# Gated-delta branch: the second triangular factor is updated by its own products instead of a transposition, and several small steps move to another place or engine

### What is the reference?

```python
def gdn_scan(q, k, v, log_a, beta, S0):
    ...
    def step(S, xs):
        q_, k_, v_, g_, b_ = xs
        gam = jnp.cumsum(g_, axis=-1)
        L = jnp.exp(jnp.where(incl, gam[..., :, None] - gam[..., None, :], -jnp.inf))
        kb = k_ * b_[..., None]
        A = jnp.where(strict, jnp.einsum('bhtd,bhsd->bhts', kb, k_) * L, 0.0)
        rhs = jnp.concatenate([v_ * b_[..., None], kb * jnp.exp(gam)[..., None]], axis=-1)
        X = lax.linalg.triangular_solve(A + eye, rhs, left_side=True, lower=True, unit_diagonal=True)
        u, w = X[..., :GDN_DV], X[..., GDN_DV:]
        v_new = u - jnp.einsum('bhtd,bhdv->bhtv', w, S)
        attn = jnp.einsum('bhtd,bhsd->bhts', q_, k_) * L
        ...

# in token_mixer: a depthwise convolution of width 4 over q, k, v ahead of the scan
ucat = jnp.concatenate([conv_buf, u], axis=1)
conv = sum(cw[j] * ucat[:, j:j + T] for j in range(4))
conv_buf_new = ucat[:, T:]
```

### What does the change do?

Six things are changed. In each of levels 1 to 4 the transposition of Ui on TensorE and its copy to T (VectorE) are left out; instead the matmul of `gPU` with `gT` is made in both orders, the second into bank 6, and VectorE subtracts that from T. The transpositions of the scaled q move from slot 1 to slot 0, beside those of q and k, with their waits; q's and k's copies and those of the scaled q on ScalarE then stand together in slot 0, behind one semaphore step. At slot 2 the wait for the scaled q's copies stands one matmul earlier. The copies of the convolution weights `gcw` move from ScalarE to VectorE. GpSimd's load of the convolution cache for pair n+2 moves from between levels 3 and 4 of pair n to behind the own work of pair n+1.

```diff
--- before.py
+++ after.py
@@ -714,25 +714,23 @@
                 if s == 0:
                     pe.wait_ge(sg["g_tokqk"], EARLIER + n + 1)
                     pe.wait_ge(sg["g_ors"], n)
-                    for bank, src in ((R[7], gtq), (R[4], gtk)):
+                    for bank, src in ((R[7], lambda a: gtq[:, a]), (R[4], lambda a: gtk[:, a]),
+                                      (R[6], lambda a: gqp[:, a, 0]), (R[5], lambda a: gqp[:, a, 1])):
+                        if bank is R[6]:
+                            pe.wait_ge(sg["g_qp"], n + 1)
+                            pe.wait_ge(sg["g_tail_out"], n + 1)
+                        if bank is R[5]:
+                            pe.wait_ge(sg["g_tokv"], EARLIER + n + 1)
                         for a in range(3):
-                            last = turn(bank[:, a * P:(a + 1) * P], src[:, a], ident[:, :])
-                    last.then_inc(sg["g_qk_turned"], 1)
-                if s == 1:
-                    pe.wait_ge(sg["g_qp"], n + 1)
-                    pe.wait_ge(sg["g_tail_out"], n + 1)
-                    pe.wait_ge(sg["g_tokv"], EARLIER + n + 1)
-                    for e, bank in enumerate((R[6], R[5])):
-                        for a in range(3):
-                            last = turn(bank[:, a * P:(a + 1) * P], gqp[:, a, e], ident[:, :])
+                            last = turn(bank[:, a * P:(a + 1) * P], src(a), ident[:, :])
                     last.then_inc(sg["g_qk_turned"], 1)
                 if s == 2:
 
                     pe.wait_ge(sg["g_gr"], EARLIER + n + 1)
                     for a in range(2):
-                        mm(R[2 + a][:, 0:2 * P], m_incl[:, :], gGR[:, a, 0].rearrange("p e s -> p (e s)"), start=True, stop=True)
                         if a == 1:
                             pe.wait_ge(sg["g_qpt"], EARLIER + n + 1)
+                        mm(R[2 + a][:, 0:2 * P], m_incl[:, :], gGR[:, a, 0].rearrange("p e s -> p (e s)"), start=True, stop=True)
                         mm(R[2 + a][:, 2 * P:4 * P], m_str[:, :], gGR[:, a, 1].rearrange("p e s -> p (e s)"), start=True, stop=True)
                     mm(R[5][0:NS, 0:64], smask[:, :], gGRs[:, 0].rearrange("p e s -> p (e s)"), start=True, stop=True)
                     mm(R[5][0:NS, 64:128], m_str_s[:, :], gGRs[:, 1].rearrange("p e s -> p (e s)"), start=True,
@@ -762,10 +760,6 @@
                         pe.wait_ge(sg["g_u1"], EARLIER + n + 1)
                     else:
                         pe.wait_ge(sg["g_unew"], 5 * n + l - 1)
-                    if l > 1:
-                        pe.wait_ge(sg["g_qkm"], EARLIER + n + 1)
-                        for p in range(4):
-                            turn(R[6][:, p * P:(p + 1) * P], gUi[:, p, :], ident[:, :])
                     for p in range(4):
                         last = mm(R[3][:, p * P:(p + 1) * P], glev[:, l % 2, p, :], gUi[:, p, :], start=True, stop=True)
                     if l == 1:
@@ -782,6 +776,9 @@
                         pe.wait_ge(sg["g_tnew"], 4 * n + l - 1)
                     for p in range(4):
                         last = mm(R[2][:, p * P:(p + 1) * P], gT[:, p, :], gPU[:, p, :], start=True, stop=True)
+                    if l < 5:
+                        for p in range(4):
+                            last = mm(R[6][:, p * P:(p + 1) * P], gPU[:, p, :], gT[:, p, :], start=True, stop=True)
                     if l == 1:
                         for e in range(2):
                             last = mm(R[4][0:NS, e * NS:(e + 1) * NS], gTs[:, e, :], gPUs[:, e, :], start=True, stop=True)
@@ -1142,13 +1139,6 @@
 
 
             def delta_own(at, s, j):
-                if s == 5:
-                    act.wait_ge(sg["g_tap"], 4 * j)
-                    for k, (first, mul, size) in enumerate(((0, 1, 1), (GJ, 1, 1), (2 * GJ, 2, 2))):
-                        src = taps[:, :, first + j * mul:first + j * mul + size] if isinstance(j, int) else \
-                            taps[:, :, bass.ds(first + j * mul, size)]
-                        last = f(gcw[:, k:k + size, :].rearrange("p b a -> p a b"), src, ACT.Copy)
-                    last.then_inc(sg["g_cw"], 1)
                 if s in (8, 16, 24, 32):
                     k = s // 8 - 1
                     slab_done(at, k)
@@ -1205,11 +1195,9 @@
 
             def delta_prev(s, n, slot):
                 if s == 0:
-                    act.wait_ge(sg["g_qk_turned"], 2 * n + 1)
+                    act.wait_ge(sg["g_qk_turned"], n + 1)
                     f(gqT[:, :], R[7][:, 0:T], ACT.Copy)
                     f(gkT[:, :], R[4][:, 0:T], ACT.Copy).then_inc(sg["g_qkt"], 1)
-                if s == 1:
-                    act.wait_ge(sg["g_qk_turned"], 2 * n + 2)
                     for e in range(2):
                         bank = (R[6], R[5])[e]
                         f(gqpT[:, e, :], bank[:, 0:TP], ACT.Copy)
@@ -1697,6 +1685,11 @@
 
             def delta_own(at, s, j):
                 if s == 5:
+                    for k, (first, mul, size) in enumerate(((0, 1, 1), (GJ, 1, 1), (2 * GJ, 2, 2))):
+                        src = taps[:, :, first + j * mul:first + j * mul + size] if isinstance(j, int) else \
+                            taps[:, :, bass.ds(first + j * mul, size)]
+                        last = copy(gcw[:, k:k + size, :].rearrange("p b a -> p a b"), src)
+                    last.then_inc(sg["g_cw"], 1)
                     dve.wait_ge(sg["g_halo_turned"], j + 1)
                     copy(sample_of(gU[:, :, :], 0)[:, :, :, 0:3], R[7][:, :].rearrange("p (c r) -> p c r", c=4)[:, :, 0:24].rearrange("p c (b s) -> p c b s", s=3)
                          ).then_inc(sg["g_halo"], 1)
@@ -1734,7 +1727,7 @@
                 if s == 44:
                     dve.wait_ge(sg["g_rs"], EARLIER + j + 1)
                     dve.wait_ge(sg["g_sc"], EARLIER + j + 1)
-                    dve.wait_ge(sg["g_qk_turned"], 2 * j)
+                    dve.wait_ge(sg["g_qk_turned"], j)
                     for a in range(3):
                         m, bank = (P if a < 2 else NS), (R[2], R[3], R[5])[a]
                         ts(gtq[0:m, a, :], bank[0:m, 0:P], gss[0:m, 2, a, 0:1], QSCALE, MUL, MUL)
@@ -1783,11 +1776,6 @@
                     tt_(gUi[:, :, :], ident[:, :].unsqueeze(1).to_broadcast([P, 4, P]), R[2][:, :].rearrange("p (q s) -> p q s", s=P), SUB)
                     tt_(gUs[0:NS, :, :], ident[0:NS, 0:NS].unsqueeze(1).to_broadcast([NS, 2, NS]),
                         R[4][0:NS, 0:2 * NS].rearrange("p (e s) -> p e s", s=NS), SUB).then_inc(sg["g_u1"], 1)
-                if s in PU[1:]:
-                    l = PU.index(s) + 1
-                    dve.wait_ge(sg["g_pu"], 5 * n + l)
-                    dve.wait_ge(sg["g_tnew"], 4 * n + l - 2)
-                    copy(gT[:, :, :], R[6][:, :].rearrange("p (q s) -> p q s", s=P)).then_inc(sg["g_tnew"], 1)
                 if s in UT:
                     l = UT.index(s) + 1
                     dve.wait_ge(sg["g_ut"], 5 * n + l)
@@ -1797,6 +1785,9 @@
                     if l == 1:
                         tt_(gUs[0:NS, :, :], gUs[0:NS, :, :], R[4][0:NS, 0:2 * NS].rearrange("p (e s) -> p e s", s=NS), SUB)
                     tt_(gUi[:, :, :], gUi[:, :, :], R[2][:, :].rearrange("p (q s) -> p q s", s=P), SUB).then_inc(sg["g_unew"], 1)
+                    if l < 5:
+                        dve.wait_ge(sg["g_tnew"], 4 * n + l - 1)
+                        tt_(gT[:, :, :], gT[:, :, :], R[6][:, :].rearrange("p (q s) -> p q s", s=P), SUB).then_inc(sg["g_tnew"], 1)
                 if s == 15:
                     dve.wait_ge(sg["g_qws"], n + 1)
                     tt_(guTs[:, :, :].rearrange("p e (b t) -> p e b t", t=TS), R[7][:, 64:128].rearrange("p (e b t) -> p e b t", e=2, t=TS),
@@ -2239,7 +2230,7 @@
                     last = pt(glevs[:, l], gAs[:, :, :], levm[0:NS, l, 0:NS].unsqueeze(1).to_broadcast([NS, 2, NS]), MUL)
                 last.then_inc(sg["g_lev"], 1)
 
-            def prev(n, between=None, cache=False):
+            def prev(n, between=None):
                 level(n, 0)
                 level(n, 1)
                 pool.wait_ge(sg["g_lev"], 6 * n + 1)
@@ -2253,9 +2244,6 @@
                     pt(gat[:, a], gGR[:, a, 1], gQKm[:, a, :].unsqueeze(1).to_broadcast([P, 2, P]), MUL)
                 pt(gats[0:NS, :, :], gGRs[:, 1], gQKms[:, :].unsqueeze(1).to_broadcast([NS, 2, NS]), MUL).then_inc(sg["g_attn"], 1)
                 level(n, 3)
-                if cache:
-                    pool.wait_ge(sg["g_halo_turned"], n + 2)
-                    load_cache(n + 2)
                 level(n, 4)
                 store_tail(n)
                 if not (isinstance(n, int) and n == 0):
@@ -2290,10 +2278,13 @@
 
             def delta(n, cache):
 
-                prev(n, cache=cache)
+                prev(n)
                 pool.wait_ge(sg["g_stored_s"], 32 * (n + 1))
                 load_delta(n + 1)
                 own(n + 1)
+                if cache:
```

(2 more changed lines are left out.)

### What does the profiler show before the change?

One profiled execution on the slowest core, in us unless ns is written; L12 is line 12 of the kernel. 1 busy time (PEld: TensorE's weight loads), 2 busy tenths in 40 slices (PEclk: granted clock), 3 DMA queues, 4 the chain that ended last, 5 costly groups with the idle time before them and its releaser, 6 DMA issues.

```text
span 3826.8 us, 78578 instructions
## 1 busy us (share of the span) xinstructions
PE 3615.3 (94%) x25051; PEld 3301.5 (86%) x25051; DVE 2218.9 (58%) x4395; ACT 1805.4 (47%) x3850; POOL 875.6 (23%) x1035
## 2 busy tenths in 40 slices
PE   8899999999899999989999999999895999999997
PEld 2599999998889888888889898897684999999996
DVE  2466666646665666556555656546667545455555
ACT  1345445455544445546445444454463434444443
POOL 1022222201155444440344554411100000000000
PEclk9999999999999999999999999999996999999998
DMA  8645445469633334338543333368882555555553
GB/s 283 191 140 146 141 138 147 138 186 284 194 99 104 96 105 124 96 101 265 160 118 96 105 96 97 101 168 254 249 248 78 162 159 163 159 161 158 163 159 112
DMA packets 887591, 587.95 MB, mean 154 GB/s; under 512 B 23602, under 2 KB 820244, under 8 KB 886932
## 3 DMA queue, kind: packets, MB, share of 16 engines
q1 hardware_dynamic: 861268, 510.50, 46.6%
q0 software_dynamic: 26240, 76.41, 6.5%
HBM read 545.83 MB, written 40.99 MB: 153 GB/s over the span
## 4 chain that ended last, share of the span: by engine, by line
PE 81%; DVE 7%; issue 5%; ACT 3%; DMA 2%; POOL 1%; DVEq 0%; SPq 0%; ACTq 0%; POOLq 0%
PE acc L574 20%; PE acc L576 19%; PE acc L575 19%; PE acc L547 3%; PE bank L784 2%; PE bank L770 2%; PE bank L804 2%; PE bank L819 1%; ACT whi L991 1%; PE bank L586 1%; DVE wlo L1465 1%; PE bank L587 1%; DVE h_S L1619 1%; PE bank L768 1%; PE bank L657 1%
## 5 line engine op out<-in xcount | busy, mean ns | idle before, releaser
L1465 DVE TENSOR_TENSOR wlo<-raw,whi 128x512 fp32r<-128x512 f32 x1799 | 1285.9, 732 | 982.3 <-ACT whi L991 963.5
L991 ACT ACTIVATE whi<-raw 128x512 fp32r<-128x512 f32 x1799 | 1098.7, 628 | 955.2 <-PE acc L576 897.4
L574 PE MATMUL acc<-ahi,whi 128*128 128x288 f32 x4112 | 1311.3, 319 | 41.8 <-DVE alo L1957 16.2
L575 PE MATMUL acc<-alo,whi 128*128 128x288 f32 x4112 | 1239.2, 301 | 0.0
L576 PE MATMUL acc<-ahi,wlo 128*128 128x288 f32 x4112 | 1234.5, 300 | 0.0
L574 PEld LDWEIGHTS acc<-ahi,whi 128*128 128x128 f32 x4112 | 797.5, 194 | 66.0 <-issue 45.5
L575 PEld LDWEIGHTS acc<-alo,whi 128*128 128x128 f32 x4112 | 799.0, 194 | 13.2 <-issue 11.5
L576 PEld LDWEIGHTS acc<-ahi,wlo 128*128 128x128 f32 x4112 | 799.0, 194 | 0.0
L574 PE MATMUL acc<-ohi,whi 128*128 128x288 f32 x1792 | 539.2, 301 | 22.2 <-DVE olo L1993 9.6
L575 PE MATMUL acc<-olo,whi 128*128 128x288 f32 x1792 | 533.7, 298 | 0.0
L576 PE MATMUL acc<-ohi,wlo 128*128 128x288 f32 x1792 | 532.3, 297 | 0.0
(11 more groups left out here) (431 smaller groups left out, 4556.7 us busy)
## 6 DMA issues: line engine op xcount, KB each, us to landing
raw<-in_w_in SPq DMA_DIRECT2D x386, 512.0 KB, 4.1
raw<-in_w_ada SPq DMA_DIRECT2D x192, 512.0 KB, 4.7
raw<-in_w_up SPq DMA_DIRECT2D x128, 512.0 KB, 4.1
raw<-in_w_down SPq DMA_DIRECT2D x128, 512.0 KB, 3.8
raw<-in_w_out_gdn SPq DMA_DIRECT2D x64, 512.0 KB, 5.0
raw<-in_w_o SPq DMA_DIRECT2D x34, 512.0 KB, 5.0
raw<-in_w_out_hg SPq DMA_DIRECT2D x32, 512.0 KB, 5.3
g_S<-in_state_gdn POOLq DMA_DIRECT2D x32, 512.0 KB, 5.9
```

Source lines behind the costliest of these rows:

```text
L574: mm(bank[:, 0:T], whi[:, s, r, :], hi[:, kt, :], start=(kt == 0), stop=False, skip_group_check=True)
L575: mm(bank[:, 0:T], whi[:, s, r, :], lo[:, kt, :], start=False, stop=False, skip_group_check=True)
L991: f(whi[:, s], raw[:, r], ACT.Copy).then_inc(sg["hi_made"], 1)
L1465: tt_(wlo[:, s], raw[:, r], whi[:, s].bitcast(F32), SUB).then_inc(sg["lo_made"], 1)
```

### How fast was the old version?

| | |
|---|---|
| median of 3 executions | 3828.32 us (3826.03 to 3836.87) |
| the profiled execution, own time | 3828.32 us |
| its span in the profile | 3826.8 us |
| TensorE busy, matmul / weight load | 3615.3 us (94%) / 3301.5 us (86%) |
| VectorE / ScalarE / GpSimd busy | 58% / 47% / 23% |
| chain that ended last, by engine | TensorE 81%, VectorE 7%, issue 5%, ScalarE 3%, DMA 2%, GpSimd 1% |
| mean granted TensorE clock | 0.957 of full speed |
| stretch 1048 to 1545 us (first half of the GDN loop) | TensorE 471.67 us of 497, VectorE 302.82, ScalarE 243.35, GpSimd 244.71, clock 0.96 |

### Faster or slower?

Run time went up by 0.95%.

| | before | after |
|---|---|---|
| median | 3832.60 us, 4 runs (3826.03 to 3841.69) | 3867.65 us, 4 runs (3865.06 to 3881.84) |
| ratio of the times | | 1.0095 (95% interval 1.0078 to 1.0113) |
| span of the profiled execution | 3826.8 us | 3862.0 us |
| its mean granted TensorE clock | 0.957 | 0.960 |

The account below looks back on a forecast made before the run. The prediction took TensorE to bound the GDN loop. From 3828 us it added 32 us for the extra matmuls and took off 6 us for the scaled q's move, giving 3854 us, range 3838 to 3868 us.

Parts of the forecast that it names:

- added TensorE work counts in full: Levels 1 to 4: four float32 matmuls replacing four transpositions add 0.46 us, 64 times, to TensorE's queue; 32 us taken.
- VectorE's copy of the transposed matrix: Levels 1 to 4: VectorE's copy becomes a subtraction of the same size, and nothing waits for it; no time counted.
- a clock under full speed: Extra matmuls of levels 1 to 4: 29 us becomes 31 us at the granted clock of 0.96; 32 us taken.
- the wait at the first mask swallows the late cache load: Cache load, 1 to 2 us late: the 31.1 us wait two slots later ends at the same moment; no loss.
- The transpositions in slot 0: Scaled q: its copies hold TensorE less at L736, against a new wait for the scaling; 0.4 us gained per pair, 6 us in all.
- small and off the path: Convolution weight copies moved to VectorE: claimed to be small and off the path; no time counted.

### Why the prediction had the direction right and the size too small

**The main cause: a transposition was replaced by float32 matmuls on the engine that bounds the loop.** The prediction said that TensorE bounds the loop over head pairs, so that added TensorE work counts in full, and priced it at 32 us, from four transpositions at 0.60 us and four matmuls at 1.06 us, 64 times. With that part of the change alone the kernel took 3853.88 us against 3834.35, +19.5 us (13 to 27), of a whole loss of 35 us (3867.65 against 3832.60); no other part reached that. The step was right in kind and too high by 12 us. Some 5 us of this are a wait that the prediction did not see: it held VectorE's copy of the transposed matrix for something that nothing waits for, but the copy stood ahead of a small subtraction for which TensorE waited 4.9 us in all, and without the copy that wait is gone. The rest, about 7 us, goes with the clock. With each time multiplied by its mean granted clock ("at full clock") the part costs 26.4 us, and the mean granted clock was 0.9580, against 0.9562 of the kernel before in the same set. The prediction went the other way at this point: it added 2 to 3 us for a clock under full speed, as if the share of low clock stayed and was paid on the new work too.

**The second cause, and the step that failed: that the wait at the first mask swallows the late cache load.** The prediction saw that the load of the convolution cache, issued only at the end of the next pair's own work on GpSimd, would land 1 to 2 us late, and it did: TensorE waited 20.0 us for it in 13 of the pairs, 1.5 us each. It also saw that the wait at the first mask (31.1 us) would shrink in return; it fell to 6.6 us. So far the sum holds. What it took for granted is that nothing else depends on when TensorE passes the slots between. TensorE's matmuls of these slots also free the buffers of the weight pieces. With the cache load alone moved, ScalarE's high split of a weight piece waited 2.72 us for them where it had waited 1.09, and so began at the same time as TensorE's transpositions of the first mask (1400.72 and 1400.65), where it had begun 2 us ahead of them (1305.14 against 1307.12). VectorE's low split came after that, and in VectorE's queue this split stands ahead of Ui's first value, which the first product needs. It fell among GpSimd's mask operations and lasted 2.45 us in place of 0.99, and TensorE waited for Ui. With the cache load alone moved the kernel took 3850.47 us against 3835.03 (ratio 1.0029, 1.0015 to 1.0044; +13 us at full clock), with 16.7 us of wait at the first product. With the load put back in a kernel that had all else but the weight copies changed, the time fell from 3866.24 to 3853.83 us (16 us at full clock) and that wait from 17.0 to 3.8. The prediction had 0 us for it; it costs 11 to 16. That the late load causes it is shown by these two comparisons. That it is the length of the split on which the wait hangs is shown within one kernel, that with only the weight copies put back: where the split lasted 2.2 to 2.6 us (nine pairs) TensorE waited 1.5 us, and where it lasted 0.69 to 0.83 us, begun as late after the transpositions (three pairs), less than 0.1. That the length comes from GpSimd is read from the trace and agrees with the copies below, but no run took GpSimd's masks away from it.

**The transpositions in slot 0: forecast to gain 6 us, gained nothing that can be measured.** The prediction reckoned that ScalarE would hand over the scaled q sooner, but that TensorE would first wait for the scaling. Both happened: 24.8 us of wait became 12.1 us there and 9.7 us at the scaling, 3 us less in sum. The kernel with only the products and this move took 3853.83 us, that with the products alone 3853.88. The new wait was estimated at 0.9 us a pair and was 0.65; the old one shrank by 0.85 us a pair, where a gain of 0.4 us needs 1.3. Each of the 15 new waits also takes some 0.17 us more of TensorE's queue than is shown (an estimate from one wait in the trace), which would use up the 3 us. This term was too favourable by 5 to 6 us.

**The weight copies: "small and off the path" was wrong as to small, right as to the time.** Three copies of 128x4 and 128x8 elements take 4.32 us on VectorE in most pairs of the changed kernel, where three on ScalarE took 0.40 us. Put to a place where GpSimd computes nothing, they take 0.16 us each. But the kernel's time stayed at 3868.01 us, and with the copies back on ScalarE at 3866.24. With the copies beside GpSimd's masks the split behind them comes when the masks are over and takes 0.67 us; with the copies gone the split meets the masks itself and lasts up to 2.6 us. Either way Ui comes late, so that taking one of them away gives back 1 to 3 us. Reading the row of the 4.32 us in the trace of the kernel after, I held the copies for the reason of the wait at the first product; both runs said no. Alone in the kernel before, the copies took 1.38 us for three and cost 6 us at full clock (and 15 us in time, with a lower granted clock that I can't explain). The changed kernel with the load put back and the copies left on VectorE was not run.

Together: built up one part at a time, each kernel against the kernel before of its own set, the products cost 19.5 us, the slots nothing (-0.7), the cache load 13.1 and the copies 3.1. That these sum to the 35 measured is so by construction and no check. The forecast of 26 us had 12 too much for the products, some 5 too much gain from the slots, and 16 too little for the load and the copies. That its range held the measured 3867.65 us, by less than 1 us, is luck: the overpriced products stood in for a wait that it had at nothing. Also, the kernel before took 3832.60 us when it was timed beside the change, 4 us more than the 3828 from which the forecast starts.

### What carries over to other kernels?

On the engine that bounds a loop, price a replacement by start-to-start distances in the trace: four float32 transpositions cost 0.43 us here and four float32 matmuls of the same shape 0.89 us, so here the transposition was the cheaper of the two. Ask of a copy that goes what stood behind it in its queue: here that gave back 4.9 us. When a new wait is said to be swallowed by a later one, follow also what the stalled engine frees meanwhile (here the weight buffers), and ask what stands ahead of the critical step in the queues that refill them. Where two causes delay the same step, undo both before judging either: with the copies back the time moved by 1 to 3 us, with the load back as well by 12 more.

### What did the runs show of the hardware?

- **VectorE and GpSimd hold each other up.** A copy of 128x4 or 128x8 float32 elements took 164 ns beside an idle GpSimd, and 1236 ns (median; up to 3071) beside its tensor operations in the changed kernel. The Trainium skill, page "SBUF — State Buffer", section "Who interferes with whom", says that a copy within SBUF can take VectorE's two-port mode, which needs the port pair shared with GpSimd, and that whoever comes second is fully blocked for the whole instruction of the other. The trace agrees for the first of the three copies: it began 1.23 us into a mask of 2.47 us and ended with it. The second took 0.15 us. The third took 3.06 us, in which GpSimd ran four operations (0.32, 1.26, 0.32 and 1.28 us), so here the one that waits was not let in between them. With the weight copies alone moved, the first copy waited in the same way (1.24 us), but then both others took 0.15 us and GpSimd's next small operation 1.14 us, where it took 0.76 before. Which of the two gets in between is open.
- **A VectorE instruction with two inputs in SBUF and GpSimd can hold each other up too, either way.** The same section of the page "SBUF — State Buffer" of the Trainium skill says that a VectorE instruction with two inputs in SBUF contends with a GpSimd instruction that reads SBUF. The low split of the weights has two such inputs. With the cache load alone moved it took 2.45 us beside GpSimd's second mask and the operations behind it. But the split that began 0.26 us after the first mask took 0.67 us in the kernel before, as without a neighbour, and there it was the mask that took 2.43 us in place of 1.26. So the trace agrees that they contend, and either of them can be the one that pays.
- **The mean granted clock differed between kernels by as much as a part of the change was worth.** It was 0.9562 before, 0.9580 with the products alone, 0.9588 with the whole change, and 0.9545 with only the weight copies moved. Within one kernel, too, slower runs had the lower clock (the changed kernel: 3863.55 us at 0.960, 3881.84 at 0.956). In the profiled executions the gain lies in the loop: over its stretches 1048 to 1545, 1545 to 2000 and 2000 to 2450 us the clock was 0.96, 0.95 and 0.95 before, and 0.97, 0.97 and 0.96 with the products alone and with the whole change. Why the products come with a higher clock is open; the runs show only that they do, and that 19.5 us in time stand against 26 at full clock.
